# Conditioning matmuls turned round (weights of the layer stream, the conditioning vector stands), the gate-row work parted by the first convolution gate, and one rounding copy moved, in a decoder layer on one core

## What was changed

It has three parts.

1. *Conditioning.* The nine columns of `silu(c)` stand: `cs_wide` has them padded to 32 columns with zeros. A batch of `w_ada` streams: for each of the 8 feature tiles one matmul with 128 x 32 weights and 512 moving columns, into 32 of the 128 partitions of `bank_x`, taking the four strips of 32 in turn (`q = 32 * (k % 4)`), so two matmuls add up in each strip. ACT copies the bank to `ada_sum` (`ada_copy`, L872 in the new code), and `fold_up` adds the four strips and puts features back on partitions: 4 fp32 matmuls with 128 x 128 of `ada_sum` as weights and the 9 columns of `fold` moving. `fold` has four ones in each column and is made once from the identity. A batch waits for the copy of the one before it. The first four batches hold shift and scale of two feature tiles each, in two buffers (`ada`, `ada_next`), and DVE takes one ahead of every second tile of the norm. In x's loads no tile of `w_ada` is mixed any more: x comes first, then two batches, two units, and the rest in batches. In the loop one batch follows projection 0 and its fold follows projection 2.
2. *Gate rows.* One scan over 1088 columns takes the place of sixteen: the row that multiplies the running value has a zero at each chunk's first column. Behind it come `conv_gate(0)` and `conv_value(0, 0)`, and then the rest of the chain. On ACT one `split_high` moves ahead of `rows_to_exp`.
3. *The rounding copy.* ACT's `split_high` at the end of the first block moves behind the fourth square, and DVE's `split_low` that belongs to it goes from tile 3 to tile 4.

```diff
             def load_ada():
-                for j in range(AB):
-                    load_ada_tile(j)
+                if batch.turn is None and batch.n < EARLY_ADA:
+                    n, i = batch.n, batch.n % 2
+                    if n >= 2:
+                        sp.wait_ge(ada_used, n - 1)
+                    for j in range(AB):
+                        tile = 2 * n + j if j < 2 else KT + 2 * n + j - 2
+                        sp.dma_start(ada_bufs[i][:, j, :], t_in["ada_units"][tile]).then_inc(ada_in[i], 16)
+                else:
+                    sp.wait_ge(ada_used, batch())
...
             for k in range(KT):
                 sp.dma_start(x[:, k, 0:NP], t_in["x_prompt"][:, k, :]).then_inc(x_tile[k], 16)
-                load_ada_tile(k % AB)
+            load_ada()
             load_ada()
             load_unit()
             load_unit()
+            load_ada()
+            load_ada()
+            load_ada()
             load_unit()
-            for _ in range(4):
+            load_unit()
+            load_ada()
+            load_unit()
+            load_ada()
+            load_unit()
+            load_ada()
+            with repeat(sp, FG - 1, (unit, 6), (batch, 1)):
                 load_ada()
...
-            def modulate_tile(bank, j):
...
+            def modulate():
+
+                early = batch.turn is None and batch.n < EARLY_ADA
+                i = batch.n % 2 if early else 0
+                if batch.turn is not None or batch.n:
+                    pe.wait_ge(ada_copied, batch())
+                pe.wait_ge(ada_in[i], ((batch.n // 2 + 1) if early else batch(1 - EARLY_ADA // 2)) * 16 * AB)
                 for k in range(KT):
-                    last = pe.matmul(b[:, 16 * j:16 * j + NV], ada[:, j, k * P:(k + 1) * P], cs[:, k, :],
-                                     start=(k == 0), stop=(k == KT - 1))
+                    q = 32 * (k % 4)
+                    last = pe.matmul(bank_x[q:q + 32, :], cs_wide[:, k, :], ada_bufs[i][:, :, k * P:(k + 1) * P],
+                                     start=(k < 4), stop=(k >= 4))
                 last.then_inc(ada_used, 1)
+                batch.add()
+
+            def fold_up():
+
+                if folds.turn is not None or folds.n:
+                    pe.wait_ge(ada_free, folds())
+                pe.wait_ge(ada_copied, folds(1))
                 for j in range(AB):
+                    last = pe.matmul(bank_y[:, 16 * j:16 * j + NV], ada_sum[:, j * P:(j + 1) * P], fold[:], start=True, stop=True)
+                last.then_inc(ada_folded, 1)
+                folds.add()
...
             def ffn(p, ada_too):
+                at = {(1, 5): (modulate,), (2, 1): (fold_up,), (2, 2): (modulate,), (2, 6): (fold_up,), (2, 7): (modulate,),
+                      (3, 3): (fold_up,), (3, 4): (modulate,), (3, 7): (fold_up,)} if ada_too else {}
...
                     for j in range(4):
                         project(u_hi, u_lo)
-                        if ada_too:
-                            modulate_tile("x", j)
+                        if ada_too and j == 0:
+                            modulate()
+                        if ada_too and j == 2:
+                            fold_up()
...
-            pe.wait_ge(cs_ready, 1)
-            for n in range(4):
-                if n == 3:
-                    pe.wait_ge(consts_ready, 1)
-                    reduce_features(ss, sq_added, KT)
-                modulate("xy"[n % 2])
+            pe.wait_ge(consts_ready, 1)
+            reduce_features(ss, sq_added, KT)
+            pe.wait_ge(cs_ready, 1)
+            pe.wait_ge(fold_ready, 1)
+            for n in range(EARLY_ADA):
+                modulate()
+                fold_up()
             ffn(0, True)
...
+            def early_copies(k):
+                for _ in range({0: 2, 1: 1, 3: 1, 7: 1}.get(k, 0)):
+                    ada_copy()
+                if k == 0:
+                    split_high()
+                    split_high()
...
-            norm(0, after_root=first_units)
+            norm(0, before_tile=early_copies)
             ffn(True)
-            norm(1, after_squares=split_high)
+            norm(1, before_square=lambda k: split_high() if k == 4 else None, after_squares=split_high)
...
             conv_gate(0, 0)
-            rows_to_exp()
             jobs.take_unit()
             split_high()
+            rows_to_exp()
             conv_gate(0, 1)
...
-                        if m % 4 == 3 and (final is None or (more and m == 3)):
+                        if m % 4 == 3 and final is None:
                             split_low()
                         if final is not None and m:
                             sum_tile(m - 1)
+                        if final is not None and more and m == 4:
+                            split_low()
...
-            for a, L in segs:
-                dve.tensor_tensor_scan(r(ROW_B, a, a + L), r(ROW_1, a, a + L), r(ROW_Z, a, a + L), 0.0, ALU.mult, ALU.add)
+            dve.tensor_tensor_scan(r(ROW_B), r(ROW_1), r(ROW_Z), 0.0, ALU.mult, ALU.add)
+            dve.memset(glu[:, :, 0:PAST], 0.0)
+            conv_gate(0)
+            conv_value(0, 0)
+            dve.drain()
+            dve.tensor_tensor(r(ROW_Q), r(ROW_I), r(ROW_B), ALU.subtract)
```

More of the change, by code:

```diff
@@ L240, in trunk @@
         w_in = [sem(f"w_in{i}") for i in range(2)]
-        ada_in = [sem(f"ada_in{i}") for i in range(AB)]
+        ada_in = [sem(f"ada_in{i}") for i in range(2)]
         w_split, unit_done, part_done = sem("w_split"), sem("unit_done"), sem("part_done")
@@ L540, in _ @@
         def _(pe):
-            jobs, batch = Jobs(), Tally()
+            jobs, batch, folds = Jobs(), Tally(), Tally()
             hid = Tally()
@@ L639, in ffn, with between, step @@
             def ffn(p, ada_too):
-                def early(n):
-                    return (lambda k: modulate_tile("xy"[n % 2], k // 2) if k % 2 else None) if ada_too else None
-                project_pair(u_hi, u_lo, h_ready, p * KT, (lambda k: modulate_tile("xy"[k // 4], k % 4)) if ada_too else None)
-                project(u_hi, u_lo, between=early(2))
-                project(u_hi, u_lo, between=early(3))
+                at = {(1, 5): (modulate,), (2, 1): (fold_up,), (2, 2): (modulate,), (2, 6): (fold_up,), (2, 7): (modulate,),
+                      (3, 3): (fold_up,), (3, 4): (modulate,), (3, 7): (fold_up,)} if ada_too else {}
+                def between(n):
+                    def step(k):
+                        for do in at.get((n, k), ()):
+                            do()
+                    return step
+                project_pair(u_hi, u_lo, h_ready, p * KT, between(1))
+                project(u_hi, u_lo, between=between(2))
+                project(u_hi, u_lo, between=between(3))
                 hid.add(2)
-                extra = [(batch, 1)] if ada_too else []
+                extra = [(batch, 1), (folds, 1)] if ada_too else []
                 with repeat(pe, FG - 1, *jobs.per(12, 6, 6), (hid, 2), *extra):
@@ L692, in _ @@
             pe.wait_ge(rows_act, 4)
-            pe.wait_ge(ada_free, batch.n)
+            pe.wait_ge(ada_free, folds.n)
             pe.wait_ge(tables, 5)
@@ L839, in split_high, with ada_copy @@
                 ahead.add()
+            batch = Tally()
+            def ada_copy():
+                act.wait_ge(ada_used, batch(1))
+                act.activation(ada_sum[:], bank_x[:], ACT.Copy).then_inc(ada_copied, 1)
+                batch.add()
             def squares(p, before=None):
@@ L889, in ffn @@
                     high(j, jobs.take_unit())
+                    if ada_too and j == 0:
+                        ada_copy()
+                        ada_copy()
                     split_high()
-                with repeat(act, FG - 1, *jobs.per(12, 6, 6), (ahead, 6)):
+                if ada_too:
+                    ada_copy()
+                extra = [(batch, 1)] if ada_too else []
+                with repeat(act, FG - 1, *jobs.per(12, 6, 6), (ahead, 6), *extra):
                     gate()
                     split_high()
+                    if ada_too:
+                        ada_copy()
                     up = jobs.take_unit()
@@ L1154, in scaled @@
                     ts = sample3(t[:, NP:NT])
+                    if before_tile:
+                        before_tile(k)
                     dve.drain()
```

164 lines of the change are left out of this document (78 added, 86 removed).

## The program it belongs to

```python
mod = jax.nn.silu(c) @ w_ada + b_ada
sh1, sc1, g1, sh2, sc2, g2, sh3, sc3, g3 = [t[:, None, :] for t in jnp.split(mod, N_MOD, axis=-1)]
h = _rmsnorm(x, norm_ffn1) * (1 + sc1) + sh1
x = x + 0.5 * g1 * _swiglu(h, w1_gate, w1_up, w1_down)
u = _rmsnorm(x, norm_mix) * (1 + sc2) + sh2
p = u @ w_in + b_in     # conv value, conv gate, q, k, v, o, gates a and b, i_pre, f_pre
glu = ca * jax.nn.sigmoid(cg)
hm, C, n, m = _mlstm_chunkwise(heads(q), heads(k), heads(v), ip, jax.nn.log_sigmoid(fp), C0, n0, m0, chunk)
...
x = x + g2 * (z @ w_out)
h = _rmsnorm(x, norm_ffn2) * (1 + sc3) + sh3
x = x + 0.5 * g3 * _swiglu(h, w2_gate, w2_up, w2_down)
```

## The kernel as it stood

| what | value |
|---|---|
| median of 3 runs | 3332.73 us (3329.67 to 3335.37) |
| the profiled execution, its own time | 3331.09 us |
| its span, first to last instruction | 3329.3 us |
| PE busy | 3156.6 us, 95% |
| DVE busy | 1599.6 us, 48% |
| ACT busy | 679.9 us, 20% |
| matmuls of the conditioning (L620), busy from 69 to 940 us | 103.45 us in 896 records |

### One profiled run, no edit

One profiled execution on the slowest core, in us unless ns is written; L12 is line 12 of the kernel. 1 busy time (PEld: TensorE's weight loads), 2 busy tenths in 40 slices (PEclk: granted clock), 3 DMA queues, 4 the chain that ended last, 5 costly groups with the idle time before them and its releaser, 6 DMA issues.

```text
span 3329.3 us, 46852 instructions
## 1 busy us (share of the span) xinstructions
PE 3156.6 (95%) x18860; PEld 3020.8 (91%) x18860; DVE 1599.6 (48%) x3031; ACT 679.9 (20%) x966; POOL 1.1 (0%) x9
## 2 busy tenths in 40 slices
PE   8999999999967999899899999899979999999995
PEld 8999999999967988898798897699879999999995
DVE  4233333333355954774494486475344433333445
ACT  2111111111123133123222312333122111111111
POOL 0000000000000000000000000000000000000000
PEclk8999999999989999999999999999989999999998
DMA  6321121121120122211212221232211111111111
GB/s 220 104 75 63 65 74 63 63 76 63 59 87 22 46 56 60 69 54 44 88 51 51 69 72 62 69 109 92 106 38 38 45 44 42 40 45 45 42 44 60
DMA packets 83139, 217.66 MB, mean 65 GB/s; under 512 B 28352, under 2 KB 28480, under 8 KB 82496
## 3 DMA queue, kind: packets, MB, share of 16 engines
q1 hardware_dynamic: 83000, 215.86, 20.1%
q10 hardware_dynamic: 8, 0.00, 0.0%
HBM read 184.03 MB, written 31.81 MB: 65 GB/s over the span
## 4 chain that ended last, share of the span: by engine, by line
PE 79%; DVE 14%; DVEq 3%; issue 2%; ACT 1%; DMA 0%; ACTq 0%; SPq 0%
PE slots L558 66%; DVE y L1106 8%; PE bank_x L620 3%; PE bank_x L741 2%; DVE w_lo L1101 1%; DVEq L1429 1%; PE bank_y L620 1%; PE bank_x L748 1%; PE bank_x L733 1%; PE bank_y L745 1%; PE bank_y L750 1%; DVE work L1143 1%; DVE work L1134 1%; DVEq L1158 1%; PE bank_y L723 1%
## 5 line engine op out<-in xcount | busy, mean ns | idle before, releaser
L558 PE MATMUL slots<-u_hi,w_hi 128*128 128x364 f32 (+1 forms) x4032 | 926.4, 338 | 61.0 <-DVE w_lo L1101 24.8
L558 PE MATMUL slots<-u_hi,w_lo 128*128 128x364 f32 (+1 forms) x4032 | 897.9, 331 | 0.0
L558 PE MATMUL slots<-u_lo,w_hi 128*128 128x364 f32 (+1 forms) x4032 | 895.3, 330 | 0.0
L558 PEld LDWEIGHTS slots<-u_hi,w_hi 128*128 128x128 f32 x4032 | 695.7, 190 | 90.2 <-issue 81.5
L558 PEld LDWEIGHTS slots<-u_hi,w_lo 128*128 128x128 f32 x4032 | 703.6, 190 | 9.0 <-issue 8.5
L558 PEld LDWEIGHTS slots<-u_lo,w_hi 128*128 128x128 f32 x4032 | 704.9, 190 | 0.0
L1101 DVE TENSOR_TENSOR w_lo<-w_raw,w_hi 128x1024 fp32r<-128x1024 f32 x220 | 268.5, 1221 | 483.4 <-ACT w_hi L838 482.4
L838 ACT ACTIVATE w_hi<-w_raw 128x1024 fp32r<-128x1024 f32 x220 | 231.5, 1052 | 810.5 <-PE slots L558 803.6
L1106 DVE SCALAR_TENSOR_TENSOR y<-glu,dw_cur,y 128x1024 f32 (+1 forms) x240 | 307.6, 1282 | 10.6 <-issue 1.4
L1106 DVE SCALAR_TENSOR_TENSOR x<-slots,m_g,x 128x728 f32<-128x728 f32 x368 | 257.8, 743 | 0.0
L1199 DVE TENSOR_TENSOR work<-work,slots 128x1092 f32<-128x1092 f32 x44 | 56.9, 1293 | 402.2 <-PE slots L558 401.8
(11 more groups left out here) (219 smaller groups left out, 2064.1 us busy)
## 6 DMA issues: line engine op xcount, KB each, us to landing
w_raw<-w_units_dram SPq DMA_DIRECT2D x220, 512.0 KB, 3.6
ada<-ada_units_dram SPq DMA_DIRECT2D x72, 512.0 KB, 4.3
st<-state_dram SPq DMA_DIRECT2D x32, 257.0 KB, 3.7
C_s_out<-st SPq DMA_DIRECT2D x32, 257.0 KB, 4.4
x_keep<-x SPq DMA_DIRECT2D x1, 4368.0 KB, 12.7
ga_keep<-th SPq DMA_DIRECT2D x8, 546.0 KB, 5.9
gb_keep<-th SPq DMA_DIRECT2D x8, 546.0 KB, 5.9
th<-gb_keep SPq DMA_DIRECT2D x8, 546.0 KB, 4.8
```

Source lines behind the costliest of these rows:

```text
L558: last = pe.matmul(slots[:, s, g, 0:b - a], w_of(w), r[:, k, a:b], start=(k == 0 and q == 0), stop=(k == K - 1 and q == 2))
```

## Expected

PE was taken to bound the kernel, with 79% of the chain that ended last. The terms -18.9 + 6 - 13 - 6 - 15 sum to -47 us, from 3331.09 to 3284, or 3285 on the median's scale; range 3244 to 3342.

## On the chip

Run time went down by 2.2%.

The changed kernel takes 3256.72 us, the median of 4 runs (3255.66 to 3263.06); the kernel before took 3334.05 beside it (4 runs, 3329.67 to 3337.14). The ratio is 0.9775, with a 95% interval from 0.9763 to 0.9787: 77 us less. The forecast was 3285, and rival 1 ("all four strips at once") 3253. The profiled execution took 3257.31 us by its own time and has a span of 3255.5 us.

The account below looks back on a forecast made before the run.

Parts of the forecast that it names:

- rival 1: Conditioning batches: all four strips stream at once, a batch takes 1.7 us, total 3253 us; chance 0.18.
- The batch: Conditioning: only neighbouring matmuls' records overlap, so a batch takes 9 of 16 record times, 3.9 us, 4.7 with its fold.
- Loop: Ten turns of the feed-forward loop: a batch with fold replaces four tiles a turn; -18.9 us, ends -39.9 and +11.1.
- First four projections: Batches 4 to 7: sixteen tiles go, four batches with folds and new PE waits come; +6 us, ends -2 and +18.
- Start: Ahead of the first block: x loads first, first feed-forward matmul near 56 us instead of 69.0; -13 us.
- rival 3: No overlap between strips and a low clock at the start, first block starting at 89 us; total 3361 us; chance 0.10.
- The rounding copy: End of the first block: the first square follows its tile and DVE's wait of 6.29 us falls nearly whole; -6 us.
- Gate rows: Mixer's first units: PE's 13.69 us wait for a split goes, with the half-speed start behind it; -15 us, ends -13 and -16.
- rival 2: Conditioning batches: no overlap at all, 6.9 us a batch, 7.7 with the fold, total 3335 us; chance 0.20.

Follow-up runs that it names:

- one, two and four strips: The changed kernel with a batch's eight matmuls all in one strip (3336.2 us) or alternating between two (3282.62 us); four strips is the changed kernel itself (3256.72 us).
- parts 2 and 3 together: The kernel before with only the parted gate rows and the moved rounding copy, its own conditioning kept: 3310.26 us, ratio 0.9933, 22 us less.

## Review

### Why the prediction was right or wrong

**The batch, the step that failed.** "records start in program order, the two of one matmul follow each other since they use the same strip, and the second of one runs beside the first of the next. That gives 9 record times of the 16, 3.9 us." It is four record times, 1.85 us. The rate for a record (0.43) was right, the overlap was not: strips don't wait for each other. The order rule of the page TensorE: Matmul & The Clock Gate in the Trainium skill, part 3, led me there; one, two and four strips at 6.98, 3.56 and 1.85 us leave no place between strips for the order as I used it, the two records of a matmul ahead of the next matmul (no view names a record's strip, so whether the program has them in that order isn't shown). They agree with the sentence on independent tiles on the page TensorEngine Tiling (Array Packing) in the Trainium skill, section Tiling Modes. That sentence carried rival 1, which I gave 0.18; the time came out 4 us from it. That 3257 lies in my range at all is owed to rival 1, which the range takes in, and not to the mechanism that I forecast with.

With 1.85 in its place the terms are these:

- *Loop.* The fold was taken at 0.85 and measures 0.79 (191.79, where the row from 143.74 ends, to 192.58). 10 x (1.85 + 0.79 - 6.76) is -41.2. The wait for `hid_lo` behind the loop was forecast 1.7 longer and is: 3.93 against 2.25. That gives -39.5; measured -38.4. The loop's first unit begins at the low clock, 13.60 against 12.04 us, a loss of 1.6 which I had counted in the stretch before.
- *First four projections.* The places and sizes of the waits were right: 1.97 (forecast 1.7), 0.18 (0.5), 3.00 (3.1), 4.12 (4.3), and none for the load (0.8). Slow records behind the waits are there as forecast: 8.95 for 36 records at 105.24 against 6.16 at 91.65, 2.8 us. With four batches and folds at 2.64, -27.0 + 10.6 + 9.3 + 2.8 make -4.3; measured -4.0. The term was +6 mainly since each of four batches was 2 us too dear.
- *Start.* I had written "if batches cost 1.7, DVE's pace still sets 53, -16"; it is 51.99, -17.0. The order there is as forecast: the sum of squares comes first, at 21.75, and the last fold waits for DVE (3.15 us, for `mods`). The condition of rival 3, a low clock there, holds in part: the four batches ahead of the block last 2.06, 1.92, 3.50 and 3.25 us, the last two at a granted clock of 0.54 and 0.58. It did not set the start, since PE waits for DVE behind them all the same.

**The rounding copy.** Forecast -6, measured -5.1 in the change, and 6.2 at the same place when undone. PE's 4.69 fell to 0.77.

**Gate rows.** Forecast -15, measured -16.2. The scan was taken at 2.5 and measures 2.41; PE waits for nothing, and the clock does not fall. Undone it costs 15.4 by the profiled spans.

**What no step had**: the 6.9 us given back, at the turns of the head loop. No term could have found it by rows of the places that the change touches; but the earlier trace rows gives "issue" 2% of the chain, some 60 us of waiting without a releaser (1.8% in the chain of waits), of which 10.5 stood at the head loop's turns, and I did not ask where.

The right direction thus rests on right places and one wrong price: without overlap (one strip) the same change measures no gain, as rival 2 said (3335 forecast, 3336.2 measured).

### What to carry to other kernels

Where one matmul price decides a change and the trace has no row for it, ask what the hardware would have to share for the lower and for the upper end, and give the two ends the weight of that answer; the middle that I took had no sharing behind it that the runs bear out. Narrow weights are cheap only if neighbours go to different strips of the array: the same 16 records cost nearly four times as much in one strip (6.98 against 1.85 us). And look for waits without a releaser at the turns of long loops: an edit far away can lengthen them, and writing out a loop of three turns on the engine that bounds the kernel was worth 18 us, nearly as much as parts 2 and 3 together (22).

### What the runs showed of the hardware

- Each strip of 32 output partitions takes its records on its own, fp32 matmuls of two records too: loads of weights come in groups of as many as there are strips, 0.43 us apart.
- An engine's jump back to the start of a long loop stops it for 5 to 9 us, and packets of instructions land within that time. PE and DVE both show it (6.29 and 5.03 us at the same turn). It does not depend on 1.35 MB of other transfers at that moment (PE's two waits 8.9 us with them, 9.3 without), it changes by 1 to 4 us a turn when the code lies 8 instructions further on, and straight code in its place has none (the loop written out, and the changed kernel's step from the third head to the fourth, at 1849.99 us). The feed-forward loop of the same kernel, with 456 PE records a turn against 16 units of 72 and more in the head loop, shows no such wait (turn 74.69 = 48.05 + 0.79 + 24.00 + 1.85).
- One scan over 1088 columns takes 2.41 us, sixteen scans over the same columns 3.22.
